# Gated recurrence of a decoder layer: the output gate's products placed between the level products of the first eight slots

## The chip, the cores and the metric

The kernel runs on one core of a Trainium2 chip. The metric is the device time of one execution in microseconds (us). TensorE's granted clock is given as a share of its full speed: 1.00 is 2.4 GHz and 0.50 is 1.2 GHz.

## What is computed

One step of a two-layer decoder for 1024 prompt tokens and 64 sample tokens (8 sequences of 8), 1088 columns in all, with a model width of 1024. Each layer has a mixer of three head groups (a short convolution, a gated linear recurrence, a sparse attention), an output projection, a cross-attention and an MLP. The change is in the recurrence:

```python
f = lb_l + (1.0 - lb_l) * sigmoid(g_f);  kk = (1.0 - lb_l) * (1.0 - sigmoid(g_f))
# per chunk, b = cumsum(log f) inside the chunk, S the carried state of a head (64 x 64)
inter = (q * exp(b)) @ S
att   = sum_k q[t,k] * exp(b[t,k] - b[s,k]) * kk[s,k]     # s <= t
S     = exp(b_last) * S + (kk * exp(b_last - b)).T @ v
o_hg  = (inter + att @ v), normalised by its mean square over the head, times hg_norm
y_hg  = o_hg * sigmoid(g_g)                               # g_g = x @ w_in[:, 1536:1792]
```

The gate `g_g` is read only in the last line.

## The kernel before, in words

Everything is float32. `mixer_block` holds one program for each engine, and semaphores join them; each engine runs its own list in the order written.

TensorE (lines 882 to 1058) first projects the input, which lies transposed in `XT` (region A). `feat` (884) makes 128 output features for all 1088 tokens: eight k-steps, each with products of 512, 512 and 64 columns, into one of two halves of PSUM. `tok` (894) makes token-major values. The order is: features 0 to 7, keys/values and queries (with transposes), features 8 and 9 (the forget gate G_F), the nine value tiles G_I, and last features 10 and 11, the output gate G_G (line 934). ScalarE copies each feature out of PSUM (line 1072).

Then comes the recurrence, in tiles of 128 tokens (nine, the last of 64), in three groups of three (`HG_GROUPS`). A group has eight slots: slot 0 takes the diagonal, and slots 1 to 7 the levels 64, 32, ..., 1. For a level L (1 to 21 over the groups), VectorE and GpSimd each form the differences of b for one half of the features (`diff`, 808, lines 816 and 817), ScalarE takes the exponential (`level`, 1113, line 1120), GpSimd multiplies by keys and queries (`mult`, 1254, lines 1260 and 1261), TensorE makes four head products a tile (`heads_att`, 940, line 949) into one of two halves of PSUM banks 0 to 3, and VectorE keeps the right part of them with a masked copy (`keep_att`, 1339, line 1353). A head product may start when all but one of those before it are kept. `diff` of level L waits for the products of level L-3. The text calls the four products of `heads_att` for one tile a head product; it shows as eight records of the trace.

All engines loop over the slot numbers k = 0 to 29. Each places the later work of a tile there as well: `turn` (transposed keys, line 963, from slot 9), `out` (the tile's output and the state, lines 978, 988, 1010 and 1365, from slot 10), `norm` (line 1030) and `unit` (1389). Ahead of its loop ScalarE copies the two gate features around level 1, and takes the exponentials of `KH` (1126) and of b into `E0` (1128); VectorE forms the end differences (1333) ahead of its loop, and the product `KH` at k = 1 (1407), the product `QT` at k = 2 (1410) and the convolution's result at k = 3 (1414, into `YT`, which shares region A with `XT`). GpSimd clears the tiles 4 and up at line 1271 ahead of its loop, once the gate is projected, and scales the gate by `hg_norm` at k = 8 (line 1289). ScalarE takes the gate's sigmoid at k = 7 (line 1167), with a table load on either side. SyncE loads the gate's weights when the queries are projected, and the sample states `S0` when the gate is.

Of the kernel before, what the change touches and what calls it, by code (L numbers as in the profile page):

```python
# [730 lines left out]
def mixer_block(e):  # L731
# [27 lines left out]
    s_D = [sem(f"hg_diff{c}") for c in range(2)]  # L759
    s_kx, s_e0, s_gg, s_nv, s_nl = (sem(n) for n in (  # L760
        "hg_end_exp", "hg_start_exp", "hg_gate_out", "hg_mean_sq", "hg_mean_sq_log"))
    s_hz, s_ap, s_ad, s_kp, s_ke, s_pp, s_sv, s_op, s_oe = (sem(n) for n in (
# [8 lines left out]
    VB = at("S", 2 * TOK, 4, DB, HD)  # L771
    E0 = at("A", 4 * TOK, 2, TOK)

# [57 lines left out]
    with nc.Block() as block:  # L831
        @block.sync
        def _(sp):
            for n, (c0, w) in enumerate(WBLK):
                if n >= 2:

                    if n == 2:
                        sp.wait_ge(s_fp, 4)
                    if n == 3:
                        sp.wait_ge(s_fp, 8)  # L840
                    if n == 4:
                        sp.wait_ge(s_up, NT)
                    if n == 5:
                        sp.wait_ge(s_up, 2 * NT)
                if n:
                    sp.dma_start(WB[n % 2][:, :, 0:w],
                                 lay(i["w_in"], layer).rearrange("l (k p) n -> p (l k) n", p=P)[:, :, c0:c0 + w]
                                 ).then_inc(s_wl[n % 2], 16)
                if n == 3:

                    for t in range(NT):
                        sp.wait_ge(s_rot, t + 1)
                        dst = (lay(o["k_prompt"], layer)[:, 0, tcol(t)].rearrange("l s d -> (l s) d") if t < NT - 1
                               else lay(o["k_sample"], layer).rearrange("l b s d -> (l b s) d"))
                        sp.dma_start(dst, rk[0:rows(t), t % 2, 0:256]).then_inc(s_krd[t % 2], 16)
                    sp.dma_start(lay(o["v_prompt"], layer).rearrange("l b (t p) d -> p (l b t) d", p=P),
                                 V[:, 0:NT - 1, :]).then_inc(s_co, 16)
                    sp.dma_start(lay(o["v_sample"], layer).rearrange("l b s d -> (l b s) d"),
                                 V[0:NS, NT - 1, :]).then_inc(s_co, 16)
# [6 lines left out]

            sp.wait_ge(s_fp, 12)
            sp.wait_ge(s_up, 3 * NT)
# [14 lines left out]
        def _(pe):  # L883
# [48 lines left out]
            pe.wait_ge(s_wl[1], 48)  # L932
            for c in range(2):
                feat(10 + c, WB[1], c)

            pe.wait_ge(s_fe, 12)
            pe.wait_ge(s_ue, 3 * NT)
            na = 0
# [96 lines left out]
            for k in range(len(work)):  # L1035
                if k < len(slots):
# [5 lines left out]
                    for t in range(ta, tb):  # L1042
                        if t == NT - 1 and m >= DT:
                            continue
                        if n:
                            heads_att(t, GL[(7 * g + n) % 3], GL[(7 * g + n) % 3], ta * P, m)
                        else:
                            heads_att(t, KK, GQ, 0, 0)
                if k == len(slots):
                    pe.wait_ge(s_ad, na)  # L1050
# [10 lines left out]
        def _(act):  # L1061
# [59 lines left out]

            feat()
            level(1)
            feat()
            act.wait_ge(s_kd, 1)
            act.activation(KH, KH, ACT.Exp).then_inc(s_kx, 1)
            act.wait_ge(s_fp, 12)
            act.activation(E0, BB, ACT.Exp).then_inc(s_e0, 1)

# [26 lines left out]
            for k in range(len(work)):  # L1156
# [6 lines left out]
                for t in todo(k, "norm"):  # L1163
                    root(t)
                if k == 7:
                    act.wait_ge(s_fe, 12)
                    act.activation(GG, GG, ACT.Sigmoid).then_inc(s_sg, 1)
                    act.preload_act_table_set("natural_log_exp_and_others")
# [3 lines left out]
        def _(pool):  # L1172
# [95 lines left out]
            mult(1)  # L1268
            pool.wait_ge(s_fp, 12)
            pool.wait_ge(s_up, 3 * NT)  # L1270
            pool.memset(at("W", 6016, 1536), 0.0).then_inc(s_hz, 1)
            for k in range(len(work)):
                L = nlev(k)
                if L and L + 2 <= 21:
# [3 lines left out]
                if k == len(slots) - 1:  # L1278
                    pool.wait_ge(s_D[0], 21)
                    pool.wait_ge(s_D[1], 21)  # L1280
                    for h in range(4):
# [3 lines left out]
                                           ).then_inc(s_vb, 1)  # L1285
                if k == 8:
                    pool.wait_ge(s_sg, 2)
# [10 lines left out]
        def _(dve):  # L1298
# [57 lines left out]
            def state(t):  # L1356
                if t < NT - 1:
# [6 lines left out]
                    for c in range(2):  # L1364
                        ins = dve.scalar_tensor_tensor(st(t + 1)[:, c, :], st(t)[:, c, :],
                                                       E0[:, c, t * P + P - 1:t * P + P],
                                                       bank(7)[:, c * HD:(c + 1) * HD], ALU.mult, ALU.add)
# [5 lines left out]
                for c in range(2):  # L1373
                    x = S0[:, :, c, :]
                    last = E0[:, c, SEQ:TOK].rearrange("p (b s) -> p b s", b=DB)[:, :, DT - 1:DT]
                    ch(dve.tensor_tensor(x, x, last.broadcast_to([P, DB, HD]), ALU.mult))
                dve.wait_ge(s_pp, NT)
# [18 lines left out]
            for k in range(len(work)):  # L1396
# [11 lines left out]
                if k == 2:  # L1408
                    dve.wait_ge(s_e0, 1)
                    ch(dve.tensor_tensor(QT, GQ, E0, ALU.mult))  # L1410
                    dve.engine_nop().then_inc(s_qs, 1)
                if k == 3:
                    dve.wait_ge(s_cv, 1)
# [1189 lines left out]
```

## Time and profile before

| | |
|---|---|
| time, median of 3 runs | 4323.99 us (4317.39 to 4327.75) |
| the profiled execution | 4322.88 us, its span 4320.7 us |
| TensorE busy | 3892.0 us, 90% of the span |
| VectorE, GpSimd, ScalarE busy | 2085.3, 1178.7, 976.9 us |
| mean granted clock of TensorE | 0.916 |

The profile is of one execution. Busy time is the union of an engine's instructions; the timeline merges neighbours of one kind to one row, with their number and the idle time ahead of them with what ended it. A float32 product shows as two records of TensorE.

### The profile page before, as it was taken

The page shows a single profiled execution, that of the slowest core. Times are in us where ns is not written, and L with a number is a line of the kernel's source. Part 1 is how long each engine was busy: PE and PEld are TensorE (multiplying, and loading weights), DVE is VectorE, ACT ScalarE, POOL GpSimd, SP SyncE. Part 2 cuts the span into 40 slices and gives each one's busy share as a digit, 9 for nine tenths or more (in the row PEclk, how much of TensorE's full clock was granted, in tenths as well). Part 3 has the DMA queues.
Part 4 walks back from the last instruction along what each step waited for, and adds up shares of the span by engine and source line. Part 5 has one row for each costly group of instructions (what it writes and reads, how often), then busy time and mean ns, then how long its engine had stood idle before and what let it go on. Part 6 is the DMA issues. An engine that isn't in the chain of part 4 may idle for free. (4 is left out here: it accounts for less than half of the span.)

```text
span 4320.7 us, 50474 instructions
## 1 busy us (share of the span) xinstructions
PE 3892.0 (90%) x19162; PEld 2697.3 (62%) x19162; DVE 2085.3 (48%) x4141; ACT 976.9 (23%) x1922; POOL 1178.7 (27%) x1047
## 2 busy tenths in 40 slices
PE   6899987889997999999779998878899979999995
PEld 4344564444566988899643446644445678889884
DVE  5799555422134333333667994554222243333336
ACT  3201234421122221121231012244111221112212
POOL 3014662213023121121330156533120232122213
PEclk9899957999998999999879998589999889999998
DMA  3111003460211111111021010044410121111101
GB/s 138 41 44 46 5 1 119 151 208 0 78 40 59 54 43 39 39 39 49 0 94 39 27 43 6 2 161 157 158 47 31 39 78 39 39 39 49 48 29 41
DMA packets 143023, 254.97 MB, mean 59 GB/s; under 512 B 24578, under 2 KB 76163, under 8 KB 142595
## 3 DMA queue, kind: packets, MB, share of 16 engines
q1 hardware_dynamic: 130562, 215.00, 14.7%
q0 software_dynamic: 12288, 37.76, 2.5%
q8 instruction: 98, 1.61, 0.2%
q14 instruction: 75, 0.61, 0.0%
HBM read 231.31 MB, written 21.42 MB: 58 GB/s over the span
## 5 line engine op out<-in xcount | busy, mean ns | idle before, releaser
L2352 PE MATMUL ps<-ffn_parts 128*128 128x512 f32 (+1 forms) x3456 | 811.1, 394 | 21.2 <-DVE arena L2482 21.2
L2342 PE MATMUL ps<-ffn_parts 128*128 128x384 f32 (+1 forms) x4608 | 779.2, 330 | 25.2 <-POOL ffn_parts L2427 25.2
L2342 PEld LDWEIGHTS ps<-ffn_parts 128*128 128x128 f32 x4608 | 774.9, 189 | 30.4 <-POOL ffn_parts L2427 26.1
L2352 PEld LDWEIGHTS ps<-ffn_parts 128*128 128x128 f32 (+1 forms) x3456 | 628.9, 183 | 192.1 <-DVE arena L2482 38.9
L2482 DVE TENSOR_TENSOR arena<-arena,ps 128x1024 f32<-128x1024 f32 (+1 forms) x288 | 351.3, 1220 | 342.5 <-PE ps L2352 338.3
L889 PE MATMUL ps<-arena,arena_rest 128*128 128x512 f32 (+1 forms) x1152 | 379.0, 492 | 3.7 <-PEq L445 2.7
L2432 POOL TENSOR_TENSOR ffn_parts<-arena,ffn_parts 128x1024 fp32r<-128x1024 f32 x64 | 154.2, 2409 | 611.6 <-ACT ffn_parts L2386 611.6
L899 PE MATMUL ps<-arena_rest,arena 128*128 128x512 f32 (+3 forms) x864 | 318.7, 526 | 2.3 <-ACT arena_rest L1072 2.3
L889 PEld LDWEIGHTS ps<-arena,arena_rest 128*128 128x128 f32 x1152 | 191.6, 193 | 193.1 <-issue 191.8
L322 DVE TENSOR_SCALAR_CACHE_REDUCE arena_rest<-arena_rest,small 128x384 bf16<-128x384 f32 (+4 forms) x330 | 278.8, 875 | 2.1
L1936 PE MATMUL ps<-arena_rest,arena 128*128 128x512 f32 (+1 forms) x576 | 255.9, 604 | 21.4 <-DMA arena_rest<-in_w_out 21.4
L2474 DVE TENSOR_TENSOR arena<-arena 128x384 f32<-128x384 f32 (+1 forms) x96 | 78.5, 843 | 364.0 <-ACT arena L2405 364.0
L899 PEld LDWEIGHTS ps<-arena_rest,arena 128*128 128x128 f32 (+1 forms) x864 | 157.7, 185 | 142.3 <-issue 130.9
L1860 POOL TENSOR_TENSOR arena<-arena,arena_rest 128x1024 f32<-128x1024 f32 (+1 forms) x36 | 84.4, 2346 | 550.6 <-DVE arena L1852 550.6
L2386 ACT CAST ffn_parts<-arena 128x1024 fp32r<-128x1024 f32 x64 | 67.1, 1049 | 644.7 <-PE ps L2352 618.5
L1497 POOL DMA_INDIRECT arena_rest<-in_kv,kv_rows x128 | 135.3, 1057 | 279.0 <-PE ps L1611 241.3
L1936 PEld LDWEIGHTS ps<-arena_rest,arena 128*128 128x128 f32 (+1 forms) x576 | 106.9, 188 | 160.5 <-issue 137.1
L318 DVE TENSOR_SCALAR_CACHE_REDUCE arena_rest<-arena_rest,small 128x1088 bf16<-128x1088 f32 (+1 forms) x132 | 168.0, 1311 | 2.3
L949 PE MATMUL ps<-arena_rest 64*128 64x64 f32 (+2 forms) x1088 | 127.6, 405 | 45.5 <-POOLq L1263 23.9
L2427 POOL TENSOR_TENSOR ffn_parts<-arena,ffn_parts 128x512 fp32r<-128x512 f32 x64 | 82.3, 1297 | 305.5 <-ACT ffn_parts L2383 305.5
L2474 DVE TENSOR_TENSOR ffn_raw<-ffn_raw 128x384 f32<-128x384 f32 (+1 forms) x96 | 48.4, 532 | 241.9 <-ACT ffn_raw L2405 241.9
L2427 POOL TENSOR_TENSOR ffn_parts<-ffn_raw,ffn_parts 128x512 fp32r<-128x512 f32 x64 | 84.8, 1334 | 278.8 <-ACT ffn_parts L2383 278.8
(291 smaller groups left out, 5066.6 us busy)
## 6 DMA issues: line engine op xcount, KB each, us to landing
arena_rest<-in_kv SPq DMA_DIRECT2D x128, 256.0 KB
arena<-in_w_down SPq DMA_DIRECT2D x32, 1024.0 KB, 7.6
arena_rest<-in_w_in SPq DMA_DIRECT2D x10, 2048.0 KB, 8.3
ffn_raw<-in_w_up SPq DMA_DIRECT2D x16, 1024.0 KB, 5.9
arena<-in_w_up SPq DMA_DIRECT2D x16, 1024.0 KB, 5.9
out_y_prompt<-arena SPq DMA_DIRECT2D x3, 4096.0 KB, 14.5
arena<-out_y_prompt SPq DMA_DIRECT2D x2, 4096.0 KB, 25.1
arena_rest<-in_mem_kT SPq DMA_DIRECT2D x16, 512.0 KB, 7.5
```

Source lines behind the costliest of these rows:

```text
L318: ch.mark(dve.tensor_scalar(M16[:, moff:moff + w], S[:, off:off + w], thr[:, i:i + 1], None, op, ALU.add, accum_out=cnt[:, i:i + 1]))
L322: ch.mark(dve.tensor_scalar(M16[:, moff:moff + w], S[:, off:off + w], thr[:, i:i + 1], None, op, ALU.add, accum_out=cnt[:, i:i + 1]))
L889: ins = pe.matmul(ps[:, (f % 2) * 1536 + a:(f % 2) * 1536 + b], buf[:, k, c * P:(c + 1) * P], XT[:, k, a:b], start=(k == 0), stop=(k == KC ...
L899: ins = pe.matmul(bank(6 + u % 2, w)[0:R, :], XT[:, k, tcol(t)], buf[:, k, c0:c0 + w], start=(k == 0), stop=(k == KC - 1))
L949: ins = pe.matmul(second(ps[0:R, a:a + R], m), lhs[part, c, cols], second(rhs[part, c, cols], m), start=True, stop=True)
L1497: pool.indirect_dma_start(KV[b % 2][1][:, pg, :], None, i["kv"].rearrange("n p w -> (n p) w"), bass.IndirectOffsetOnAxis(ap=e["kvrow"][:, ...
L1936: ins = pe.matmul(bank(2 * (t % 2) + a)[0:R, :], YT[:, k, tcol(t)], WO[:, k, 512 * a:512 * a + 512], start=(k == 0), stop=(k == KC - 1))
L2342: ins = pe.matmul(bank(3 * c + b, y - x), w[:, k, :], h[:, k, x:y], start=(k == 0 and h is HH and w is WH), stop=(k == KC - 1 and w is WL))
L2352: ins = pe.matmul(bank(b0 + a)[0:R, :], u[:, c, tcol(t)], d[:, c, 512 * a:512 * a + 512], start=(c == 0 and u is UH and d is DH), stop=(c ...
L2427: pool.tensor_tensor(WL[:, ks, :], WU[n][:, ks, c * P:(c + 1) * P], WH[:, ks, :], ALU.subtract).then_inc(s_uh, 1)
L2432: pool.tensor_tensor(DL[:, c, :], WD[:, c, :], DH[:, c, :], ALU.subtract).then_inc(s_dl, 1)
L2482: dve.tensor_tensor(X[0:R, t, :], X[0:R, t, :], ps[0:R, b0:b0 + 1024], ALU.add).then_inc(s_ad, 1)
```

## The change

The gate's 48 products leave their place ahead of the recurrence. Two of them follow each head product of slots 0 to 7, the first half of the features in slots 0 to 3 and the second in slots 4 to 7; both halves use PSUM banks 5 to 7, so that the second waits for ScalarE's copy of the first (`s_ge`). ScalarE copies them at k = 3 and k = 7, and takes the sigmoid at k = 8 instead of 7. GpSimd clears the tiles at k = 8 and scales the gate at k = 9. VectorE copies the convolution's result at k = 9, since `XT` is read until then. The gate's weights go to the place of those tiles. `E0` (in region A) is gone: the exponential goes into `QT` directly and is multiplied there in place, and the two sets of last columns that the state needs get small exponentials of their own (`EP`, `ES`). The waits for the twelfth feature at the state load and elsewhere are gone.

```diff
-    E0 = at("A", 4 * TOK, 2, TOK)
+    WG = at("W", 6016, KC, 256)
+    EP, ES = (e["stat"][:, 16 * n:16 * n + 16].rearrange("p (c n) -> p c n", c=2) for n in range(2))
 ...
-                    sp.dma_start(WB[n % 2][:, :, 0:w],
+                    sp.dma_start(WB[n % 2] if n < 5 else WG,
 ...
-            sp.wait_ge(s_fp, 12)
             sp.wait_ge(s_up, 3 * NT)
             sp.dma_start(S0.rearrange("p b c v -> p (b c) v"),
 ...
             pe.wait_ge(s_wl[1], 48)
-            for c in range(2):
-                feat(10 + c, WB[1], c)
-
-            pe.wait_ge(s_fe, 12)
+            pe.wait_ge(s_fe, 10)
             pe.wait_ge(s_ue, 3 * NT)
+
+            def gate(n):
+                c, n = divmod(n, 3 * KC)
+                k, (a, b) = n // 3, ((0, 512), (512, 1024), (1024, TOK))[n % 3]
+                if c and n == 0:
+                    pe.wait_ge(s_ge, 1)
+                ins = pe.matmul(ps[:, 2560 + a:2560 + b], WG[:, k, c * P:(c + 1) * P], XT[:, k, a:b],
+                                start=(k == 0), stop=(k == KC - 1), skip_group_check=True)
+                if n == 3 * KC - 1:
+                    ins.then_inc(s_gp, 1)
 ...
                             heads_att(t, KK, GQ, 0, 0)
+                        if g == 0:
+                            gate(2 * (3 * n + t))
+                            gate(2 * (3 * n + t) + 1)
 ...
-            feat()
             level(1)
-            feat()
             act.wait_ge(s_kd, 1)
             act.activation(KH, KH, ACT.Exp).then_inc(s_kx, 1)
-            act.wait_ge(s_fp, 12)
-            act.activation(E0, BB, ACT.Exp).then_inc(s_e0, 1)
+            act.activation(EP, BB[:, :, P - 1:SEQ:P], ACT.Exp)
+            act.activation(ES, BB[:, :, SEQ + DT - 1:TOK:DT], ACT.Exp)
+            act.activation(QT, BB, ACT.Exp).then_inc(s_e0, 1)
+
+            def gate(c):
+                act.wait_ge(s_gp, c + 1)
+                act.copy(GG[:, c, :], ps[:, 2560:2560 + TOK]).then_inc(s_ge, 1)
 ...
-                if k == 7:
-                    act.wait_ge(s_fe, 12)
+                if k in (3, 7):
+                    gate(k // 4)
+                if k == 8:
+                    act.wait_ge(s_ge, 2)
                     act.activation(GG, GG, ACT.Sigmoid).then_inc(s_sg, 1)
 ...
-            pool.wait_ge(s_fp, 12)
-            pool.wait_ge(s_up, 3 * NT)
-            pool.memset(at("W", 6016, 1536), 0.0).then_inc(s_hz, 1)
             for k in range(len(work)):
+                if k == 8:
+                    pool.wait_ge(s_gp, 2)
+                    pool.memset(at("W", 6016, 1536), 0.0).then_inc(s_hz, 1)
 ...
-                if k == 8:
+                if k == 9:
                     pool.wait_ge(s_sg, 2)
 ...
-                                                       E0[:, c, t * P + P - 1:t * P + P],
+                                                       EP[:, c, t:t + 1],
 ...
-                    ch(dve.tensor_tensor(QT, GQ, E0, ALU.mult))
+                    ch(dve.tensor_tensor(QT, GQ, QT, ALU.mult))
                     dve.engine_nop().then_inc(s_qs, 1)
-                if k == 3:
+                if k == 9:
+                    dve.wait_ge(s_gp, 2)
                     dve.wait_ge(s_cv, 1)
                     ch.mark(dve.tensor_copy(YT[:, 0:2, :], CB))
```

## Rows read from the trace of the kernel before

**Rows 1.** The page: engine totals, and TensorE's weight loads of line 889.
```profile
PE 3892.0 (90%) x19162; PEld 2697.3 (62%) x19162; DVE 2085.3 (48%) x4141; ACT 976.9 (23%) x1922; POOL 1178.7 (27%) x1047
...
L889 PEld LDWEIGHTS ps<-arena,arena_rest 128*128 128x128 f32 x1152 | 191.6, 193 | 193.1 <-issue 191.8
```
**Rows 2.** Timeline of TensorE, layer 1: start, us, engine, line, operation, records, idle before.
```profile
494.50 31.25 PE L889 MATMUL ps<-arena,arena_rest 128*128 128x512 f32 x96
526.90 1.16 PE L949 MATMUL ps<-arena_rest 64*128 64x128 f32 x16 [1.16 <-ACT arena_rest L1072]
...
531.00 0.66 PE L949 MATMUL ps<-arena_rest 64*128 64x64 f32 x8 [0.33 <-DVE arena_rest L1353]
536.35 2.83 PE L949 MATMUL ps<-arena_rest 64*128 64x64 f32 x24 [4.69 <-POOLq L1263]
...
557.73 8.04 PE L949 MATMUL ps<-arena_rest 64*128 64x64 f32 x64 [0.81 <-DVE arena_rest L1353]
```
**Rows 3.** Busy TensorE and granted clock (last but two) in stretches of time.
```profile
429.43:434.70 5.27, 5.27 (x8) 0.50 0.01 2
434.80:463.00 28.20, 28.20 (x88) 1.00 0.00 0
531.70:533.70 2.00, 0.00 (x0) 1.00 0.04 8
494.50:525.70 31.20, 31.20 (x97) 1.00 0.00 0
557.73:565.70 7.97, 7.97 (x64) 0.50 0.00 0
571.00:664.00 93.00, 83.13 (x606) 0.50 0.01 2
```
**Rows 4.** Timeline of ScalarE, layer 1.
```profile
525.79 1.07 ACT L1072 COPY arena_rest<-ps 128x1088 f32<-128x1088 f32 x1 [13.71 <-PE ps L889]
526.75 2.02 ACT L1126 ACTIVATE arena_rest<-arena_rest 128x2176 f32<-128x2176 f32 x1
...
552.05 1.28 ACT L1167 ACT_TABLE_LOAD   x1
...
556.67 0.84 ACT L1120 ACTIVATE arena_rest<-arena_rest 128x768 f32<-128x768 f32 x1
```
**Rows 5.** Timeline of GpSimd, layer 1.
```profile
525.81 1.38 POOL L1271 MEMSET arena_rest<- 128x1536 f32 x1 [11.42 <-PE ps L889]
...
532.03 2.88 POOL L1261 TENSOR_TENSOR arena_rest<-arena_rest 128x192 f32<-128x192 f32 x1
...
545.45 1.46 POOL L816 TENSOR_TENSOR arena_rest<-arena_rest 128x192 f32<-128x192 f32 x1
...
561.32 6.06 POOL L1289 TENSOR_SCALAR arena_rest<-arena_rest,par 128x1088 f32<-128x1088 f32 x2
567.46 0.51 POOL L816 TENSOR_TENSOR arena_rest<-arena_rest 128x192 f32<-128x192 f32 x1
...
570.99 0.51 POOL L816 TENSOR_TENSOR arena_rest<-arena_rest 128x192 f32<-128x192 f32 x1
```
**Rows 6.** Timeline of VectorE, layer 1.
```profile
505.29 2.82 DVE L1333 TENSOR_TENSOR arena_rest<-arena_rest 128x1024 f32<-128x1024 f32 x4
527.67 1.35 DVE L1353 COPY_PREDICATED arena_rest<-msk,ps 128x512 f32<-128x512 uint8 x2 [19.56 <-PE ps L949]
...
532.05 2.41 DVE L1407 TENSOR_TENSOR arena_rest<-arena_rest 128x2176 f32<-128x2176 f32 x1
...
545.26 1.29 DVE L1414 COPY arena<-arena_rest 128x2176 f32<-128x2176 f32 x1
```
**Rows 7.** Timeline of TensorE, layer 2: the gate's block.
```profile
2638.03 31.25 PE L889 MATMUL ps<-arena,arena_rest 128*128 128x512 f32 x96
```
**Rows 8.** Timeline of TensorE, layer 1, slots 11 and 12.
```profile
576.88 2.83 PE L949 MATMUL ps<-arena_rest 64*128 64x64 f32 x24
...
582.00 2.83 PE L949 MATMUL ps<-arena_rest 64*128 64x64 f32 x24
```

More of the change, by code:

```diff
@@ L759, in mixer_block @@
     s_D = [sem(f"hg_diff{c}") for c in range(2)]
-    s_kx, s_e0, s_gg, s_nv, s_nl = (sem(n) for n in (
-        "hg_end_exp", "hg_start_exp", "hg_gate_out", "hg_mean_sq", "hg_mean_sq_log"))
+    s_kx, s_e0, s_gp, s_ge, s_nv, s_nl = (sem(n) for n in (
+        "hg_end_exp", "hg_start_exp", "out_gate_done", "out_gate_copied", "hg_mean_sq", "hg_mean_sq_log"))
     s_hz, s_ap, s_ad, s_kp, s_ke, s_pp, s_sv, s_op, s_oe = (sem(n) for n in (
@@ L1374, in state @@
                     x = S0[:, :, c, :]
-                    last = E0[:, c, SEQ:TOK].rearrange("p (b s) -> p b s", b=DB)[:, :, DT - 1:DT]
-                    ch(dve.tensor_tensor(x, x, last.broadcast_to([P, DB, HD]), ALU.mult))
+                    ch(dve.tensor_tensor(x, x, ES[:, c, :].unsqueeze(2).broadcast_to([P, DB, HD]), ALU.mult))
                 dve.wait_ge(s_pp, NT)
```

## The prediction

> **What bounds the kernel now.** I read the engine totals first, then the four engines in order of time through the stretch that the change touches, then the granted clock there. The totals say that TensorE is busy for 90% of the span [rows 1]. That is a mean over stages, and this stretch is different. The gate's 48 products (eight k-steps, two halves, 512, 512 and 64 columns) stand as one block of 31.25 us behind the value products, at full clock [rows 2, 3]. Only then come the recurrence's slots: 24 head products of three tiles each, of which slots 0 to 7 run from 526.9 to about 560.8 us (slot 7 is the first 24 of the 64 records that take 8.04 us from 557.73) [rows 2]. Inside these 34 us TensorE has pauses; the slots are paced by the chain differences (VectorE and GpSimd), exponential (ScalarE), product (GpSimd), then TensorE and VectorE's masked copy. While the gate's block runs, that chain stands still: ScalarE is next due to copy the gate's second half at 525.79, and the two large exponentials and level 2 come behind it [rows 4]; GpSimd's clearing of the tiles at 525.81 waits for the same product [rows 5]. VectorE has finished scan and end differences at 508.1 and waits for the first head products until 527.67 [rows 6]. So up to 18.6 us (526.75 minus 508.1) lie between what the chain could do and what it does, in each of two layers; layer 2 repeats the pattern (the gate's block takes 31.25 us there too) [rows 7].
>
> **What is removed ahead of the slots.** (Times are those of layer 1 throughout.) TensorE reaches slot 0 at about 495.0 instead of 526.9 (the last value copy takes 0.4 us behind 494.5). Each tile's head product is now followed by two gate products; after tiles 0 and 1, at about 499, four of the 48 are done (three wide, one narrow). Tile 2 needs VectorE's first masked copy, and VectorE is in its end differences until 508.1; with 0.7 us for the copy (1.35 for two) [rows 6] TensorE starts again at **509.0**. About 10 us of the 31.9 gained are thus lost at once in a new pause.
>
> **What the slots then cost.** The gate's block gives 31.25 us / (16 x 1088 columns) = 1.795 ns a column: 0.92 us for 512 columns, 0.115 for 64. Behind the restart are left all but three wide and one narrow product: 31.25 - 2.87 = **28.4 us**. Of head products 22 are left. At half clock (0.50) one takes 0.94 us (2.83 for 24 records, which are three) [rows 2]. At full clock the trace shows them only in ones and twos: 0.58 (1.16 for two) and 0.66; inside a stream half of 0.94, 0.47, would be the floor. I take 0.50, since they now stand in a stream: **11.0 us**. TensorE's own work is thus 39.4 us where the whole chain took 34 before, so TensorE becomes the bound of slots 0 to 7. The other engines fit beneath it: a slot costs TensorE 3 x 0.50 + 3.9 = 5.4 us, and GpSimd 3.5 to 3.6 (567.46 to 570.99) [rows 5].
>
> **The clock.** Before, TensorE's pause of 4.7 us ahead of slot 2 took it from 1.00 to 0.50, and it stayed there through all later slots, even in 8 us without a gap [rows 2, 3]: these narrow head products never brought it back. After another pause, the dense 512-column block that begins at 429.43 ran at 0.50 for 5.3 us and then at 1.00 [rows 3]. The new 10 us pause must cost the clock too. What follows is about three quarters wide products, so I expect the return, but later than in the pure block: 7 us at half clock, half of which is lost: **+3.5 us**. Bounds: nothing, and the whole stretch at half clock, which is the first rival.
>
> **Waits inside the slots.** The second half's first product waits for ScalarE's copy of the first half (1.07 us and 0.1 to start, less 0.5 for the head product that lies between) [rows 4]: **+0.7**. Slots 3 and 4 are near their GpSimd products, because VectorE's two products of 2.41 us block GpSimd (its operation beside the first took 2.88 us; six of them usually take 3.5) [rows 5, 6]: **+0.5**. Switching between the two shapes, 46 times, is not shown here; it costs between nothing and one weight load of 0.19 us each (8.7 us) [rows 1]. The return from tile 0's output to head products at 576.88 shows no gap [rows 8], so I take **+1.0**. A gain from it is excluded: no work goes away.
>
> Sum: T, the end of slot 7's gate products, is 509.0 + 28.4 + 11.0 + 3.5 + 0.7 + 0.5 + 1.0 = **554.1**, against 560.8.
>
> **What follows behind T.** This is where most of the rest goes. ScalarE's copy of the second half cannot start before T, and level 8 stands behind it: exponential from T+1.1 to T+2.0, GpSimd's product (2.3 us) to T+4.4. Only then does GpSimd clear the tiles (1.38 us, formerly at 525.81 beside other waiting) [rows 5], to T+5.8, and VectorE's masked copy of tile 4 waits for it, so that slot 9 starts at T+6.4. ScalarE's sigmoid with its two table loads (552.05 to 556.67: 4.6 us) [rows 4] ends at T+6.6; level 9, behind it, gives GpSimd its product at T+7.5 to T+9.9. The gate's scaling on GpSimd (6.06 us) [rows 5] now comes after this product rather than ahead of it, to T+16.0. Next are the differences and product of level 10, 3.5 us, and slot 11 starts at T+19.5 plus the next item.
>
> The convolution's copy on VectorE (1.29 us) moves from slot 3, where TensorE will be the bound and its removal gives nothing, to slot 9, where it meets that scaling: between 0 and 1.29 us; beside it in slot 3 a GpSimd difference took 1.46 us instead of 0.51 [rows 5, 6], so I take 0.8. The Trainium skill (SBUF - State Buffer, "SBUF: two separate sides") calls the port pair of these two engines "an exclusive lock, not a bandwidth split". By that rule the whole 1.29 us could be added, and this sum would be 0.5 us worse in each layer; the 2.88 us row agrees with the rule.
>
> Slot 11 thus starts at **T+20.3 = 574.4**; it started at 576.88, directly behind tile 0's output [rows 8]. From there the old order holds (TensorE needs 5.1 us up to slot 12 at 582.00, and GpSimd 3.5) [rows 5, 8], and the clock is at half again as before, since TensorE pauses for about 5 us on both sides of slot 9. In general the gain of a layer is 576.88 - (T + 20.3) = 556.6 - T; here 2.5 us, **5.0 us** in all. The small exponentials of the last columns (two, about 0.3 us each at ScalarE) lie ahead of level 2, under TensorE's work. The earlier state load (its DMA no longer waits for the gate) and the gate weights' other place cost nothing: both land beside products. The load has some 70 us before its first reader at slot 10. The profiled execution took 4322.88 us (span 4320.7); 4322.9 - 5.0 = 4317.9, and I give 4318. The median of the runs shown is 1.1 us above it.
>
> **Rivals.** (a) *The clock does not come back.* Price: gate products 56.8, head products 22 x 0.94 = 20.7, waits and switching 2.2, so T = 509.0 + 79.7 = 588.7: 556.6 - 588.7, or 32.1 us lost a layer, **4387 us**. Between these two cases each microsecond at half clock costs half of one; 7 are in my sum, so with 12 us the 2.5 us of gain are gone and from there on the change is slower; with 20 us the time is 4331. For it: no slot of the kernel before ever lifted the clock. Against: wide full-array products are three quarters of the time. (b) *Nothing is lost in the interleaving*: the clock returns at once, no wait, no switching. T = 548.4, gain 8.2 a layer: **4307 us**. (c) *The gate hides in full*, as one would hope: the chain starts 18.1 us earlier (ScalarE at 508.15 instead of 526.75, less the small exponentials): **4287 us**. Against it stands TensorE's 39.4 us of work for a stretch of 34; it could only be if head products cost nothing beside the gate's. (d) *Switching is dear*, 8.7 us: T = 561.8, 5.2 a layer lost: **4333 us**. (e) *It does not do what it says*: the gate's products only move and the pause of 10 us and the late level 8 eat all: **4323 us**, inside the forecast's own range.
>
> **How the numbers follow.** Forecast with (e), 4315 to 4328: 0.52. (b), with cases near it: 0.25. (c): 0.04. (a) in its late form: 0.10, in full: 0.03. (d): 0.06. A measurement of this kernel can tell about 0.2% (8.6 us) from no change; by that bound (b) and (c) are faster, 0.29, the forecast is the same, 0.52, and (a) and (d) are slower, 0.19. The range from 4303 to 4338 leaves out (c), the full (a) and a part of the late one, and takes in the ends of switching and of the copy.
>
> **What would show it.** Right: TensorE's head products begin about 32 us earlier, then a pause of about 10 us; some 7 us of granted clock 0.50 after it and 1.00 up to slot 7; slot 7 ends near 554 (6 to 7 us earlier); two pauses around slot 9; slot 11 and everything behind it 2 to 3 us earlier in layer 1 and 5 in layer 2. Wrong: clock at 0.50 between 516 and 554; gaps of 0.2 us at each change of shape; level 8's exponential not behind the gate's copy; or slot 11 not bound by GpSimd but by something that still holds 1.00.

## The result and the profile after

The changed kernel takes **4331.35 us** (median; 4318.76 to 4344.13), the kernel before 4325.25 us (4313.63 to 4332.13) beside it. The ratio is 1.0019, with a 95% interval from 1.0012 to 1.0026. It is slower, by 0.2%. The forecast was 5 us faster; the range held the time, the direction was wrong.

The profiled execution took 4326.61 us (span 4324.5). Its engine totals, on the page of the changed kernel (busy time, share, instructions), are nearly those of before [rows 1]:

```profile
PE 3885.2 (90%) x19162; PEld 2679.3 (62%) x19162; DVE 2085.6 (48%) x4141; ACT 976.7 (23%) x1926; POOL 1182.5 (27%) x1047
```

So the answer lies in the order of the work. Here is TensorE in layer 1 of the changed kernel (start, us, engine, line, operation, records, idle before). Everything stands 3.8 us later on this time axis, since the stages ahead, which the change doesn't touch, took that much longer in this execution: the last value product ends at 498.36 here and at 494.57 in the trace of before. 499.01 thus answers to my 495.0, 0.2 us late.

```profile
499.01 0.72 PE L956 MATMUL ps<-arena_rest 64*128 64x128 f32 x8 [0.66 <-ACT arena_rest L1118]
499.66 1.98 PE L941 MATMUL ps<-arena,arena_rest 128*128 128x512 f32 x4
...
513.99 1.22 PE L956 MATMUL ps<-arena_rest 64*128 64x128 f32 x8 [10.42 <-DVE arena_rest L1368]
515.14 2.25 PE L941 MATMUL ps<-arena,arena_rest 128*128 128x512 f32 x4
...
524.10 1.98 PE L941 MATMUL ps<-arena,arena_rest 128*128 128x512 f32 x4
526.01 0.66 PE L956 MATMUL ps<-arena_rest 64*128 64x64 f32 x8
526.61 1.35 PE L941 MATMUL ps<-arena,arena_rest 128*128 128x64 f32 x4
527.89 0.66 PE L956 MATMUL ps<-arena_rest 64*128 64x64 f32 x8
528.48 1.29 PE L941 MATMUL ps<-arena,arena_rest 128*128 128x512 f32 x4
529.70 0.66 PE L956 MATMUL ps<-arena_rest 64*128 64x64 f32 x8
530.29 1.98 PE L941 MATMUL ps<-arena,arena_rest 128*128 128x512 f32 x4
...
537.12 1.98 PE L941 MATMUL ps<-arena,arena_rest 128*128 128x512 f32 x4 [0.56 <-ACT arena_rest L1141]
...
561.30 1.16 PE L956 MATMUL ps<-arena_rest 64*128 64x128 f32 x16
...
567.97 2.82 PE L956 MATMUL ps<-arena_rest 64*128 64x64 f32 x24 [4.40 <-DVE arena_rest L1368]
...
581.99 2.83 PE L956 MATMUL ps<-arena_rest 64*128 64x64 f32 x24 [3.33 <-POOLq L1278]
```

The new pause is there (10.42 us). Behind it TensorE works almost without a gap until 561.30, the start of slot 8, as it should when it is the bound. The six rows from 524.10 on hold the work of one slot: 6.19 us up to 530.29, where I had 5.4. Slot 11 starts at 581.99; 576.88 of before [rows 8] is 580.7 on this axis, so it is 1.3 us late where it was to be 2.5 early.

The granted clock of the same kernel, in windows of time (us, busy time of PE, PEld, DVE, ACT and POOL with counts, granted clock, DMA share, GB/s):

```profile
507.00:514.00 7.00, 0.01 (x2) 0.02 (x2) 6.80 (x10) 1.67 (x2) 6.69 (x9) 0.50 0.00 0
514.00:517.00 3.00, 3.00 (x10) 1.75 (x11) 1.79 (x4) 3.00 (x4) 0.65 (x2) 0.50 0.00 0
517.20:564.50 47.30, 45.42 (x279) 25.68 (x277) 22.34 (x36) 8.90 (x11) 26.49 (x39) 1.00 0.00 1
565.00:612.00 47.00, 35.90 (x262) 27.16 (x264) 24.03 (x53) 14.61 (x29) 31.29 (x44) 0.50 0.00 1
```

The clock falls in the pause, is back 3.1 us behind the restart, holds through all the slots beside the gate, and is lost again in the pauses around slot 9, as forecast. Layer 2 of this execution does the same. ScalarE's timeline behind slot 8:

```profile
561.41 1.07 ACT L1141 COPY arena_rest<-ps 128x1088 f32<-128x1088 f32 x1 [17.52 <-PE ps L941]
562.37 0.85 ACT L1130 ACTIVATE arena_rest<-arena_rest 128x768 f32<-128x768 f32 x1
563.23 1.28 ACT L1182 ACT_TABLE_LOAD   x1
...
567.86 0.84 ACT L1130 ACTIVATE arena_rest<-arena_rest 128x768 f32<-128x768 f32 x1
```

GpSimd's timeline, in the end differences and behind slot 8:

```profile
509.50 1.42 POOL L1275 TENSOR_TENSOR arena_rest<-arena_rest 128x192 f32<-128x192 f32 x1
...
565.61 1.38 POOL L1287 MEMSET arena_rest<- 128x1536 f32 x1
...
568.78 0.60 POOL L1275 TENSOR_TENSOR arena_rest<-arena_rest 128x192 f32<-128x192 f32 x1 [0.84 <-ACT arena_rest L1130]
...
571.14 7.17 POOL L1304 TENSOR_SCALAR arena_rest<-arena_rest,par 128x1088 f32<-128x1088 f32 x2
```

And VectorE's:

```profile
509.07 4.02 DVE L1348 TENSOR_TENSOR arena_rest<-arena_rest 128x1024 f32<-128x1024 f32 x4
513.20 1.35 DVE L1368 COPY_PREDICATED arena_rest<-msk,ps 128x512 f32<-128x512 uint8 x2
...
571.16 1.30 DVE L1429 COPY arena<-arena_rest 128x2176 f32<-128x2176 f32 x1
```

Copy, exponential, clearing and scaling stand one behind the other, as the prediction put them: the clearing at 565.61 (before beside the gate's end [rows 5]), the scaling at 571.14 beside the convolution's copy, 7.17 us instead of 6.06 [rows 5].

For all comparisons below I measure in each trace **the stretch from the start of the last value product to the start of the last head product**, and count the slots' starts from the same origin. It is 147.5 and 147.4 us in the two layers of before and 149.0 in both of the profiled execution after. That is 3 us in all, while the medians lie 6.1 apart; the first experiment shows where the rest can come from.

### The profile page after: what moved, and what is told of

It reads as the page before. It is cut to its first block and busy times, and to the rows that moved or that the text cites. A ratio compares the mean times of both kernels' runs of the same rounds, so it can differ in the third digit from the quotient of the medians.

```text
span 4324.5 us, 50476 instructions
## 1 busy us (share of the span) xinstructions
PE 3885.2 (90%) x19162; PEld 2679.3 (62%) x19162; DVE 2085.6 (48%) x4141; ACT 976.7 (23%) x1926; POOL 1182.5 (27%) x1047
## 5 line engine op out<-in xcount | busy, mean ns | idle before, releaser
L2357 PE MATMUL ps<-ffn_parts 128*128 128x384 f32 (+1 forms) x4608 | 780.1, 330 | 25.8 <-POOL ffn_parts L2442 25.8
L889 PE MATMUL ps<-arena,arena_rest 128*128 128x512 f32 (+1 forms) x960 | 316.6, 493 | 3.7 <-PEq L445 2.7
L889 PEld LDWEIGHTS ps<-arena,arena_rest 128*128 128x128 f32 x960 | 160.0, 193 | 161.8 <-issue 160.5
L956 PE MATMUL ps<-arena_rest 64*128 64x64 f32 (+2 forms) x1088 | 112.3, 358 | 55.9 <-DVE arena_rest L1368 42.3
```

What stands on the lines that cost most here:

```text
L889: ins = pe.matmul(ps[:, (f % 2) * 1536 + a:(f % 2) * 1536 + b], buf[:, k, c * P:(c + 1) * P], XT[:, k, a:b], start=(k == 0), stop=(k == KC ...
L2357: ins = pe.matmul(bank(3 * c + b, y - x), w[:, k, :], h[:, k, x:y], start=(k == 0 and h is HH and w is WH), stop=(k == KC - 1 and w is WL))
```

## The experiments

In all diffs the minus lines are those of the changed kernel.

**Changed again.** The changed kernel was profiled a second time, with no edit, to see whether the clock always returns alike.

> The changed kernel once more, for a second profile and on the same chip as the two others. Theory E: the clock's return behind the pause lies at another distance from the restart than 3.1 us, slot 8 starts later than 63.3 us by half of the difference, and all else in the stretch is the same to 0.2 us. Rival (the return is fixed): the same 3.1 us and 63.3 us again.

Measured: 4336.16 us, ratio 1.0025 (1.0014 to 1.0037). Layer 1 is as in the first profile (return 3.5 us behind the restart). Layer 2 is not; windows of this execution (columns as above):

```profile
2665.00:2681.80 16.80, 16.80 (x53) 8.48 (x51) 5.45 (x7) 2.52 (x4) 7.78 (x10) 0.50 0.00 0
2682.00:2718.00 36.00, 35.44 (x220) 20.20 (x219) 16.39 (x29) 4.18 (x5) 17.48 (x26) 1.00 0.01 1
```

TensorE's timeline there:

```profile
2661.86 1.22 PE L956 MATMUL ps<-arena_rest 64*128 64x128 f32 x8 [10.40 <-DVE arena_rest L1368]
...
2665.34 1.12 PE L956 MATMUL ps<-arena_rest 64*128 64x64 f32 x8
2666.39 3.78 PE L941 MATMUL ps<-arena,arena_rest 128*128 128x512 f32 x4
```

TensorE is busy for all of 16.8 us at 0.50, three quarters of it in gate products (12.9 us), and only then, 20.1 us behind the restart, comes 1.00. Two gate products take 3.78 us instead of 1.98. Slot 8 is 7.8 us later than in layer 1 of the same execution, and the stretch is 156.8 us instead of 149.2. So the clock has **two outcomes behind this pause**, nothing between them in six layers of three profiled executions (both layers of the profile after, these two, and two of the next kernel, which differs only behind slot 8): 3 us three times and 20 us three times.

**Scaling later.** GpSimd's scaling of the gate stands behind level 10's product instead of level 9's.

```diff
-                if k == 9:
+                if k == 10:
                     pool.wait_ge(s_sg, 2)
```

> The changed kernel with the gate's scaling by hg_norm on GpSimd at k = 10 instead of k = 9, behind the product of level 10 instead of ahead of it. Theory A (behind the gate's last product, slot 11 waits for GpSimd, which is held by this scaling for 7.2 us): slot 11 starts 3.3 us earlier relative to slot 7's end, directly behind tile 0's output, of which 1 us is given back ahead of slot 12; the time falls by 4 to 5 us against the changed kernel, to about 1.000 to 1.001 of the kernel before. Rival (the stretch behind is bound by TensorE's and ScalarE's turns there): nothing moves, 1.002.

Measured: 4331.67 us, ratio 1.003 (1.0017 to 1.0042). Its windows in layer 1:

```profile
513.00:533.00 20.00, 19.94 (x62) 10.38 (x62) 7.30 (x12) 5.72 (x7) 8.50 (x12) 0.50 0.00 0
533.50:574.00 40.50, 36.14 (x224) 20.55 (x222) 16.99 (x29) 8.91 (x9) 21.07 (x32) 1.00 0.01 1
```

Its scaling, in GpSimd's timeline:

```profile
582.78 6.06 POOL L1304 TENSOR_SCALAR arena_rest<-arena_rest,par 128x1088 f32<-128x1088 f32 x2
```

From slot 8 to slot 11 it needs 17.5 us, where the changed kernel needs 20.7: the 3.2 us behind slot 8 are real. Up to slot 12 only 1.7 are left, because the scaling then lies ahead of it (24.1 and 25.8). The clock came back late in both layers of the profile, so its stretch is 155.3 us, and the whole time cannot show the small gain. The scaling's place is thus a part of the cost behind slot 8, and a small one.

**Grouped.** A slot's six gate products stand together behind the second tile's head product: two changes of shape in a slot instead of six.

```diff
+            GATES, gates = [0, 6, 0] * 8, 0
 ...
-                            gate(2 * (3 * n + t))
-                            gate(2 * (3 * n + t) + 1)
+                            for _ in range(GATES[3 * n + t]):
+                                gate(gates)
+                                gates += 1
```

> The changed kernel with the six gate products of a slot in one run behind tile 1's head product, instead of two behind each tile: the same work, two changes of shape a slot instead of six. Theory A (the slots are bound by TensorE, and each change between the narrow head products and the wide gate products costs about 0.1 us, the 6.19 us that a slot took instead of the 5.4 forecast): a slot takes about 5.8 us, slot 7 ends 3 us earlier relative to slot 0, and the time falls by some 5 us against the changed kernel (to about 1.000 of the kernel before). Rival B (the head product itself costs 0.6 us at full clock in any company): the slot stays at 6.1 to 6.2 us and the time stays at about 1.002.

Measured: 4319.50 us, ratio 0.9993 (0.9984 to 1.0002). TensorE's timeline in layer 1:

```profile
537.64 1.86 PE L957 MATMUL ps<-arena_rest 64*128 64x64 f32 x24
539.44 4.09 PE L941 MATMUL ps<-arena,arena_rest 128*128 128x512 f32 x12
543.46 1.86 PE L957 MATMUL ps<-arena_rest 64*128 64x64 f32 x24
```

This settles the slot's price. Three head products in a run take 1.80 us from start to start (537.64 to 539.44), 0.60 each: just what one took alone before ([rows 2], 0.66 with its end). The 0.50 of my sum was wrong; in a run they are no faster. The six gate products take 4.02 us, against 1.91 + 1.28 + 1.22 = 4.41 apart and 3.91 in the old block (31.25 / 8); so each change of shape costs about 0.1 us at full clock. A slot is 5.8 instead of 6.2. The stretch is 145.8 us, 1.7 less than before, so the ratio should be 0.9992: it is 0.9993. Here the clock returned 6.8 us behind the restart.

**Pause filled.** Ten wide products whose results nobody reads are added in the pause, and nothing else is changed.

```diff
                             gate(2 * (3 * n + t) + 1)
+                            if n == 0 and t == 1:
+                                for d in range(10):
+                                    pe.matmul(bank(4), WG[:, 0, 0:P], XT[:, 0, 0:512], start=True, stop=True,
+                                              skip_group_check=True)
```

> The changed kernel with ten products of 512 columns more, written to PSUM bank 4 and read by nobody, behind tile 1's gate products in slot 0: TensorE works through 8.6 of the 10.4 us in which it waits for VectorE's first masked copy. Theory E (the rest of the loss is clock: after the pause it comes back 3 us behind the restart in one execution, 7 and 20 us in others, and each costs half of that a layer): the clock stays at 1.00 through slots 0 to 7, slot 8 starts at 61 to 62 us behind the last value product instead of 63.3, and the executions lie closer together, at 4325 us, 1.000 to 1.0005 of the kernel before, with a mean clock of 0.920 or more in all. Rival (the loss is in the slots' own work and the stretch behind alone): the time stays at 1.0015 to 1.002, and the executions spread over 25 us as before.

Measured: 4322.28 us (4318.59 to 4325.26), ratio 0.9995 (0.9987 to 1.0004). TensorE's timeline in layer 1:

```profile
499.84 8.75 PE L1061 MATMUL ps<-arena,arena_rest 128*128 128x512 f32 x20
510.43 0.71 PE L956 MATMUL ps<-arena_rest 64*128 64x128 f32 x8 [1.84 <-DVE arena_rest L1372]
...
556.28 1.16 PE L956 MATMUL ps<-arena_rest 64*128 64x128 f32 x16
```

A window of it behind the restart:

```profile
512.00:517.00 5.00, 5.00 (x33) 2.77 (x31) 1.32 (x4) 3.25 (x3) 2.24 (x4) 1.00 0.00 0
```

Useless work makes the kernel **faster than the changed one, by some 10 us** (ratio 0.9995 against 1.0019, intervals apart; 13.9 us against the seven executions of changed again, run beside it). The pause is 1.84 us, and the clock stays at 1.00 up to slot 8 in both layers. Its 11 executions lie within 6.7 us; the 31 of the changed kernel lie within 25.4, the 7 of changed again within 11.0, and the 18 of the kernel before that ran beside them within 16.6. The numbers of executions differ, so these spreads are only a hint. The stretch is 147.4 us: 1.6 less than with an early return, 9.4 less than with a late one. That is the price of the pause's clock, taken alone. Even without it the interleaved products gain nothing over the kernel before (0.9987 to 1.0004).

**Pause used.** Twenty-two of the 48 gate products go into the pause, that is ten behind tile 0 and twelve behind tile 1 of slot 0, the rest thinly over all the slots.

```diff
+            GATES, gates = [10, 12, 2] + [0, 2, 2] + [1, 1, 1] * 4 + [2, 1, 1] * 2, 0
 ...
-                if k in (3, 7):
+                if k in (1, 7):
                     gate(k // 4)
```

> The changed kernel with another distribution of the same 48 gate products: the first half stands in slot 0 (10 behind tile 0, 12 behind tile 1, 2 behind tile 2), where TensorE otherwise waits 10.4 us for VectorE's first masked copy, and the second half is spread thinly over slots 1 to 7; ScalarE copies the first half at k = 1. Theory A (TensorE's work, 39 us and more behind the pause, is what binds slots 0 to 7): a slot takes about 4.5 us instead of 6.19, slot 7 ends some 13 us earlier relative to the last value product, and as the stretch behind it is unchanged, all of that stays: about 26 us less than the changed kernel, 0.9955 of the kernel before. Rival C (the chain of VectorE, ScalarE and GpSimd binds at 5 us or more a slot): less than 12 us in all, 0.999 or above.

Measured: 4342.35 us, ratio 1.0047 (1.0034 to 1.0060); the expectation failed, in its direction too. Windows of layer 1:

```profile
513.00:523.00 10.00, 8.18 (x57) 4.64 (x56) 6.25 (x11) 3.83 (x5) 6.87 (x9) 1.00 0.00 0
524.00:536.00 12.00, 12.00 (x42) 5.73 (x40) 6.23 (x10) 1.69 (x2) 8.91 (x12) 0.50 0.01 2
536.00:568.00 32.00, 32.00 (x129) 18.45 (x130) 9.46 (x18) 2.34 (x3) 8.57 (x14) 0.50 0.00 1
```

Slots 1 and 2 are fast (5.9 and 6.0 us), then the clock goes to 0.50 at 523.7 and stays there, though TensorE is busy for 32.00 of 32 us. What was gained in the pause (slot 2 at 24.9 us of the stretch, as against 25.5) is lost in the slots: slot 8 starts at 71.9 us instead of 63.3, and the stretch is 157.5 and 157.3 us. This is my rival (a) in a place that I hadn't named: not behind the pause but in the slots.

**Thick, then none.** As pause used, but four gate products in each of slots 2 to 6 and none in slot 7; slots 0 and 1 keep theirs.

```diff
-            GATES, gates = [10, 12, 2] + [0, 2, 2] + [1, 1, 1] * 4 + [2, 1, 1] * 2, 0
+            GATES, gates = [10, 12, 2] + [0, 2, 2] + [2, 1, 1] * 5 + [0, 0, 0], 0
```

> The run with the pause used, with one thing altered: the second half's 24 gate products stand four to a slot in slots 1 to 6 and none in slot 7, instead of three to a slot and eight in the last two. The copies, the clearing and the scaling stay where the changed kernel has them. The thin spread lost TensorE's clock (0.50 from 29.2 us behind the last value product on, in both layers) and ended slot 7 at 71.9 us. Theory D (the clock is what that run lost: TensorE has to be kept busy enough in the slots): the clock stays at 1.00 up to slot 7, which ends at about 52.4; slot 11 starts at about 69.5, 14 us earlier than in the changed kernel; about 4296 us, 0.9945 of the kernel before. Rival (that run lost by waits for GpSimd's products in a thin spread): the clock falls here too, slot 7 ends at 65 or later, 1.000 or above.

(The minus line is that of pause used.) Measured: 4300.01 us, ratio 0.9946 (0.9933 to 0.9959). Windows of layer 1:

```profile
514.00:547.50 33.50, 30.96 (x216) 18.02 (x216) 20.91 (x35) 8.48 (x11) 25.89 (x38) 1.00 0.01 1
549.00:572.00 23.00, 16.98 (x130) 13.32 (x129) 11.16 (x25) 7.55 (x13) 20.24 (x25) 0.50 0.00 1
```

The same 48 products and the same copies: placed closer together, and done by slot 6, they hold the clock until the gate is done, and the kernel is 44 us faster (ratio 0.9946 against 1.0047). The stretch is 135.7 us. The two kernels are alike up to slot 2, where this one has four gate products and pause used three. In pause used TensorE then waits 0.85 us for VectorE at 522.91, just ahead of the clock's fall; here the next wait is 0.68 us for GpSimd at 530.24, and the clock holds through it. Whether the thinner work or that wait cost the clock isn't shown apart.

**Early gate.** As thick, then none, and what waits for the gate is moved with it: the second copy to level 6, clearing and convolution's copy to level 7, and the scaling to level 10.

```diff
-                if k in (1, 7):
+                if k in (1, 6):
                     gate(k // 4)
 ...
-                if k == 8:
+                if k == 7:
                     pool.wait_ge(s_gp, 2)
 ...
-                if k == 9:
+                if k == 10:
                     pool.wait_ge(s_sg, 2)
 ...
-                if k == 9:
+                if k == 7:
                     dve.wait_ge(s_gp, 2)
```

> As the run with the pause used, but the second half of the gate ends with slot 6 instead of slot 7, and its copy, the clearing of the tiles and the convolution's copy follow at k = 6 and 7, the scaling at k = 10 behind the product of level 10. Theory A (the 20.7 us from the gate's last product to slot 11 are bound by ScalarE's copy, level 8, the sigmoid and GpSimd's scaling, one behind the other): slot 9 no longer waits for the cleared tiles, slot 11 starts 3 to 5 us earlier still; 34 us less than the changed kernel, about 0.993 to 0.994 of the kernel before. Rival: the end of the gate is not what the stretch behind waits for, and the time equals that of the run with the pause used.

(Minus lines are those of thick, then none.) Measured: **4293.85 us**, ratio 0.9937 (0.9924 to 0.9949): the fastest median, 27 us under the kernel before by this ratio and some 35 under the changed one (1.0019 less 0.9937). TensorE's timeline in layer 1:

```profile
545.84 0.43 PE L941 MATMUL ps<-arena,arena_rest 128*128 128x64 f32 x2
...
551.20 4.17 PE L957 MATMUL ps<-arena_rest 64*128 64x128 f32 x32 [0.53 <-DVE arena_rest L1370]
561.91 2.83 PE L957 MATMUL ps<-arena_rest 64*128 64x64 f32 x24
...
569.67 2.61 PE L957 MATMUL ps<-arena_rest 64*128 64x64 f32 x22 [2.57 <-POOLq L1280]
```

GpSimd's there:

```profile
546.34 1.38 POOL L1289 MEMSET arena_rest<- 128x1536 f32 x1 [1.74 <-PE ps L941]
...
559.63 6.24 POOL L1306 TENSOR_SCALAR arena_rest<-arena_rest,par 128x1088 f32<-128x1088 f32 x2
```

The gate's last product ends at 546.3, as against 561.4 in the changed kernel (50.1 and 63.4 us of the stretch), and the clearing is done at 547.7, ahead of slot 8 (548.5); slot 9 no longer waits 4.4 us. The stretch is 133.3 us, 14.2 less than before in each layer: 28.4 in all, against 27 measured. From thick, then none it is 2.4 us a layer (slot 11 5.0 us earlier, of which the scaling at 559.63 takes 2.6 back: slot 12, at 569.67, waits 2.57 us for GpSimd). The intervals of the two ratios overlap, so that this last step is shown by the stretch alone. The expectation's number came true in part by luck: it counted on the gain that pause used didn't bring, and its closer products, placed so that the gate ends with slot 6, also kept the clock, as thick, then none shows.

**Early and grouped.** Early gate with four gate products in one place per slot.

```diff
-            GATES, gates = [10, 12, 2] + [0, 2, 2] + [2, 1, 1] * 5 + [0, 0, 0], 0
+            GATES, gates = [10, 12, 2] + [0, 4, 0] * 6 + [0, 0, 0], 0
```

> The run with the early gate, with the four gate products of each of the slots 1 to 6 in one run behind tile 1's head product. Theory A (TensorE binds these slots, and a change of shape costs 0.1 us): a slot falls from 5.2 to about 4.7 us, slot 7 starts 2 us earlier, about 4 us less than the run with the early gate, 0.9928 of the kernel before. Rival (at this pace the chain of differences, exponential and product on the other engines already binds, or three head products in a row wait for VectorE's masked copies): the slots stay at 5.1 to 5.2 us, no gain, 0.9937 or worse.

(The minus line is that of early gate.) Measured: 4297.06 us, ratio 0.9950 (0.9936 to 0.9963): no gain over early gate. TensorE in layer 1:

```profile
524.74 0.66 PE L957 MATMUL ps<-arena_rest 64*128 64x64 f32 x8 [0.53 <-DVE arena_rest L1370]
525.88 1.11 PE L957 MATMUL ps<-arena_rest 64*128 64x64 f32 x16 [0.48 <-POOLq L1280]
...
531.68 1.11 PE L957 MATMUL ps<-arena_rest 64*128 64x64 f32 x16 [0.16 <-POOLq L1280]
```

Where the clock holds, grouping does save: slots 4 and 5 take 4.5 and 4.8 us instead of 5.1 each. But the head products of slots 2 and 3 now wait for VectorE and GpSimd (0.53, 0.48 and 0.16 us), and the clock dips there (0.50 from 32.6 to 36.0 us of layer 1's stretch, from 36.5 to 43.3 of layer 2's, behind waits of 0.68 and 1.04 us). So the stretch is 134.0 and 137.3 us instead of 133.3. Waits and lost clock together take back what grouping saves; the rival, which named the waits, had half of it.

**The stretch accounts for the kernel.** The sum of both layers' differences from 147.5, against the measured ratio times the 4325 us of before:

| kernel | stretch, layer 1 / 2 | difference, both layers | measured |
|---|---|---|---|
| changed | 149.0 / 149.0 | +3.0 | +8.2 |
| changed again | 149.2 / 156.8 | +11.0 | +10.8 |
| scaling later | 155.3 / 155.3 | +15.6 | +13.0 |
| grouped | 145.8 / 145.7 | -3.5 | -3.0 |
| pause filled | 147.4 / 147.4 | -0.2 | -2.2 |
| pause used | 157.5 / 157.3 | +19.8 | +20.3 |
| thick, then none | 135.7 / 135.7 | -23.6 | -23.4 |
| early gate | 133.3 / 133.3 | -28.4 | -27.2 |
| early and grouped | 134.0 / 137.3 | -23.7 | -21.6 |

But for the changed kernel and scaling later, the two columns lie within 2.1 us of each other. Where the clock has two outcomes, one profiled execution is not the median: for the changed kernel each late return adds 7.8 us to the 3.0, so 8.2 us would be reached with a third of the layers late, (8.2 - 3.0) / 15.6, and the 6.1 between the medians with a fifth. That is an estimate, and no run shows how often the return is late in the executions without a profile. Their mean clocks go with it, from 0.915 or 0.916 (those above 4341 us) to 0.921 (4318.76 us), while those of pause filled all lie between 0.921 and 0.923; but the kernel before shows such a slope too (0.914 at 4333.17 us, 0.917 at 4316.53). A single execution says little about the total: outside the two stretches the ten profiled executions took from 4019.7 to 4033.2 us.

## Why the prediction was wrong

Point by point, layer 1, with 3.8 us added to my times for the later axis:

- **Restart at 509.0 (512.8): measured 513.99**, in the right place, 1.2 late. VectorE's end differences took 4.02 us instead of 2.82 [rows 6], just these 1.2, now that GpSimd's level products (1.42 us the first) run beside them. I had taken the old duration over without asking what the earlier exponential sets going beside it.
- **Head products, 22 at 0.50 = 11.0: measured 0.60 each**, 13.2. The step "since they now stand in a stream" failed: the grouped kernel shows 0.60 in a run too. +2.2.
- **Switching, +1.0: measured about 0.1 for each of 46 changes**, about 4. I had bounds from 0 to 8.7 and chose from the one return at 576.88, which "shows no gap". But that return is from other shapes, and the cost is no gap: TensorE counts as busy through it, and only the distance between starts shows it. Nor is it hidden at half clock: there a single narrow product between gate products takes 1.05 us (2665.34 to 2666.39) instead of 0.94, and a whole slot of the late layer 11.6 us where twice the old block's 3.91 and 2.83 give 10.65, about 0.16 a change (an estimate). The trace of before could not decide, and the middle of the bounds would have been nearer.
- **Clock, +3.5: in the profiled execution 3.1 us at half, +1.5; in others 20 us at half.** This is the other step that failed; it weighs less in the median than head products and switching (+2.2 and +2.6, or 4.8 a layer), and more in the spread. I put one value (7 us) where there are two outcomes, 3 and 20 us, and gave the late one 0.10; it came in three layers of six. Its price, "with 20 us the time is 4331", was too low: both layers late give 4326.6 + 15.6 = 4342 (an estimate; the profiled execution of scaling later, with both late, took 4343.13), since the dearer slots lie beneath. That the median is 4331.35, like this price, is chance: it fits a mixture of the outcomes, not this case.
- **Waits inside the slots: 0.56 at ScalarE's copy (0.7) is right**; the 0.5 for GpSimd's products in slots 3 and 4 did not come, as the slower slots gave it the time.
- **T = 554.1 (557.9): measured 561.30, +3.4.** The terms: +1.2 restart, +2.2 heads, -2.0 clock, -0.6 waits leave 2.6 for switching above my 1.0, in line with the 0.1 above.
- **Behind T, 20.3 us: measured 20.7.** Copy, exponential, clearing, slot 9 at T+6.67 (6.4), table loads, scaling with the convolution's copy (7.17 us less 6.06, or 1.1, where I had taken 0.8): the chain was right in each link. The two kernels that move its links bear it out: scaling later brings slot 11 3.2 us closer to slot 8, and early gate removes the 4.4 us wait ahead of slot 9.
- **Behind slot 11 the old order holds**: right (5.1 us to slot 12, again at 0.50).

The mechanism was therefore right: TensorE becomes the bound of the slots, a pause of 10 us opens, and the gate's followers are late. Two sizes were too kind (0.50 for a head product, 1.0 for all switching), the late clock had too small a chance and too low a price, and a layer's gain of 2.5 us became a loss of 1.3 at slot 11, and of 1.5 by the end of the stretch, with the early clock, and of 9.3 with the late one. What stays open is why the clock returns at one of two times behind the same pause and the same products; the runs show that it does, and what it costs.

## What to carry to other kernels

When work moves from ahead of a slower engine's step to beside it, ask first what its own engine does in the hole that it leaves: here 10 us idle, paid with the clock, and the gain came only when nearly half of the moved work was put into the hole and the rest kept close together behind it; its followers (copy, clearing) moved up, and the scaling moved back, gave 2.4 us a layer more. Price such a move at both clock levels, with a chance for each, and profile the same kernel twice before trusting one value. Small products keep their price in a stream until a row shows them cheaper, and a change of shape has a price that no gap shows.

## What the runs showed that I had not expected

- The narrow head product (64 rows, 64 columns, 8 records) takes 0.60 us from start to start at full clock, in a run or alone. Three in a run take 1.86 us there and 2.83 at half clock [rows 2]: 1.5 times, not 2.
- Behind a pause of 10 us the same products in the same order bring the clock back after 3.1 to 3.5 us or after 20.1, with nothing between, and TensorE busy for 16.80 of 16.8 us meanwhile.
- Two orders of the same products behind the filled pause (pause used, and thick, then none): in the one the granted clock fell to 0.50 at 524 us and then stayed there with TensorE busy all the time, in the other it held to 547.5 us. It is 44 us between them.
- Ten products a layer that nobody reads, put into the pause, save some 10 us.
- VectorE's two-input operation slows from 2.82 to 4.02 us, and GpSimd's product beside it takes 1.42 us where it takes 0.59 alone. The Trainium skill (SBUF - State Buffer, "SBUF: two separate sides") calls the port pair of these two engines an exclusive lock. The rows here are in accord with that, since both engines lose when their short operations alternate, and they give the price.
